# A transformer trunk on eight cores: first loads in one queue in the order of need, the first three tiles in sequence through w_in, squares added on VectorE, memory's norm later

### What is the reference?

```python
def layer(x, ...):
    h = rmsnorm(x, g_mix)
    u = h @ w_in                                  # 1024 -> 512 (a) + 512 (val) + 512 (gate)
    glu = val * jax.nn.sigmoid(gate)
    ya = pool_mixer(concat([pool_hist, a]), ...)  # means over 2/4/8/16 rows minus the token, linear map
    yb = conv_mixer(concat([conv_hist, glu]), ...)  # depthwise width 31, LayerNorm over channels, silu
    x = x + concat([ya, yb]) @ w_out
    x = x + cross_attn(rmsnorm(x, g_attn), mk, mv, w_q, w_o)  # mk, mv = rmsnorm(mem, g_mem) @ w_k, w_v
    h = rmsnorm(x, g_ffn)
    x = x + (silu(h @ w_gate) * (h @ w_up)) @ w_down
    return x, a_ext[:, -15:], g_ext[:, -30:]
# d_model 1024, prompt 2048 rows per core, 16 sample rows per core, 256 memory rows, d_ff 2816; final rmsnorm
```

### What does the change do?

All first loads but the constants go through GpSimd's queue, in the order x0, w_in 0 and 1, x1, w_in 2 and 3, x2, w_in 4 and 5, x3, the conv state, memory, the pool state, with no wait between them. Tiles 0, 1 and 2 go through w_in one after the other. The squares of tiles 0 and 1 are added up on VectorE instead of in PSUM by eight matmuls, and ScalarE, not VectorE, writes x times gain for these two tiles. The sum for tile 2 is taken behind its second pair instead of its third. The adding up of memory's squares moves from GpSimd to VectorE, and memory's norm behind the pairs of tile 3. A first small activation with no other use comes before the first squares. GpSimd's later loads wait for other events. The diff, with context cut:

```diff
-GATES = [(0, 0), (0, 1), (1, 0), (1, 1), (0, 2), (1, 2), (0, 3), (1, 3)] + [(t, j) for t in (2, 3, 4) for j in range(4)]
+GATES = [(t, j) for t in range(5) for j in range(4)]
...
-    if key in (("n1", 0), ("n1", 1)):
-        return "sums"
-    return "addg" if key == ("mem", 0) or key == ("n3", 2) or key[0] == "n2" and key[1] else "addv"
+    return "addg" if key == ("n3", 2) or key[0] == "n2" and key[1] else "addv"
...
-    before = [k for k in NORMS[:NORMS.index(key)] if acc_of(k) == acc_of(key) and adder(k) != "sums"]
+    before = [k for k in NORMS[:NORMS.index(key)] if acc_of(k) == acc_of(key)]
     return before[-1] if before else None
...
                 b = bank_for("lnv", *key)
-                if adder(key) == "sums":
-                    for k in range(8):
-                        e.wait_ge(*S.at("sq", *key, k))
-                        e.matmul(out=bank(b)[:, 0:n], lhsT=onesf, rhs=sq[:, k % 2, 0:n], start=(k == 0), stop=(k == 7)).then_inc(
-                            *S.up("sums", *key, k))
-                    return
                 e.wait_ge(*S.at(adder(key), *key, 7))
...
                     if j == 0:
-                        e.wait_ge(*S.at("h", "n1", t, k))
+                        e.wait_ge(*(S.at("h_late2" if t == 2 else "h_late", t, k) if late(t) else S.at("h", "n1", t, k)))
                     i = e.matmul(out=bank(b)[:, 0:n], lhsT=w_in[:, 2 * j, k, :], rhs=rhs[k], start=(k == 0), stop=(k == 7))
...
             e.wait_ge(*S.at("onesf"))
-            norm_sum(("n1", 0))
-            w_in_pair(0, 0)
-            w_in_pair(0, 1)
-            norm_sum(("n1", 1))
-            w_in_pair(1, 0)
-            w_in_pair(1, 1)
-            for j in (2, 3):
-                w_in_pair(0, j)
-                w_in_pair(1, j)
-            for j in range(4):
-                w_in_pair(2, j)
-                if j == 2:
-                    norm_sum(("n1", 2))
+            for t in range(3):
+                for j in range(4):
+                    w_in_pair(t, j)
+                    if j == 1:
+                        norm_sum(("n1", t))
             w_in_a(0)
...
             conv(0)
-            norm_sum(("mem", 0))
             for j in range(4):
...
             w_in_a(2)
+            norm_sum(("mem", 0))
             conv(1, (0, 1))
...
                     if k >= 2:
-                        e.wait_ge(*S.at(adder(key), *key, k - 2 if adder(key) == "sums" else max(k - 2, 1)))
+                        e.wait_ge(*S.at(adder(key), *key, max(k - 2, 1)))
                     elif key in NORM_BEFORE:
...
                     e.activation(out=sq[:, k % 2, 0:n], in_=src[:, k, c0:c0 + n], func=AF.Square).then_inc(*S.up("sq", *key, k))
+                    if key in (("n1", 0), ("n1", 1)):
+                        e.activation(out=H[:, k, c0:c0 + n], in_=X[:, k, c0:c0 + n], func=AF.Copy, scale=col(C_GMIX + k)
+                                     ).then_inc(*S.up("h_late", key[1], k))
...
                         s = s.rearrange("p (i x) -> p i x", i=2)
-                if adder(key) == "sums":
-                    e.wait_ge(*S.at("sums", *key, 7))
-                else:
-                    e.wait_ge(*S.at("sum", *key))
+                e.wait_ge(*S.at("sum", *key))
                 e.activation(out=r, in_=s, func=AF.Ln, scale=1.0 / D, bias=epsc).then_inc(
...
             e.wait_ge(*S.at("con"))
+            e.activation(out=sq[:, 0, 0:1], in_=con[:, C_EPS:C_EPS + 1], func=AF.Square).then_inc(*S.up("table"))
+            e.wait_ge(*S.at("table"))
             squares(("n1", 0), 0, 8, [("x0",)])
             norm_rstd(("n1", 0))
-            squares(("n1", 1), 0, 8, [("x1",)])
             sigmoid(0, 0)
+            sigmoid(0, 1)
+            squares(("n1", 1), 0, 4, [("x1",)])
+            sigmoid(0, 2)
+            squares(("n1", 1), 4, 8, [])
+            sigmoid(0, 3)
             norm_rstd(("n1", 1))
-            sigmoid(0, 1)
-            for i in range(2, 8):
-                sigmoid(*GATES[i])
+            sigmoid(1, 0)
+            sigmoid(1, 1)
             squares(("n1", 2), 0, 4, [("x2a",)])
+            sigmoid(1, 2)
             e.wait_ge(*S.at("x2b"))
             squares(("n1", 2), 4, 8, [])
+            sigmoid(1, 3)
             norm_rstd(("n1", 2))
...
             norm_rstd(("n1", 3))
-            squares(("mem", 0), 0, 8, [("mem",)])
             conv_copy(0)
-            norm_rstd(("mem", 0))
             conv_sample()
...
             ln_silu(0)
+            squares(("mem", 0), 0, 4, [("mem",)])
             sigmoid(3, 2)
             ln_silu(1)
+            squares(("mem", 0), 4, 8, [])
             sigmoid(3, 3)
+            norm_rstd(("mem", 0))
             conv_copy(1, (0, 1))
...
-            def h_late(t):
-                c0, n = TILES[t]
-                for k in range(8):
-                    if t < 2 and k == 0:
-                        e.wait_ge(*S.at("x%d" % t))
-                    if t == 2 and k % 4 == 0:
+            def h_late(ks):
+                c0, n = TILES[2]
+                for k in ks:
+                    if k % 4 == 0:
                         e.wait_ge(*S.at("x2%s" % "ab"[k // 4]))
                     e.tensor_scalar(out=H[:, k, c0:c0 + n], in0=X[:, k, c0:c0 + n], scalar1=col(C_GMIX + k), scalar2=None,
-                                    op0=ALU.mult).then_inc(*S.up("h", "n1", t, k))
+                                    op0=ALU.mult).then_inc(*S.up("h_late2", 2, k))
...
             e.tensor_tensor(out=pbs, in0=col(C_PB, 4), in1=col(C_PS, 4), op=ALU.mult).then_inc(*S.up("pbs"))
-            h_late(0)
-            h_late(1)
+            chunk_adds(e, S, ("n1", 0), 1, 8)
             gate(0, 0)
-            for i in range(1, 8):
-                gate(*GATES[i])
-                glu(*GATES[i - 1])
-            glu(1, 3)
-            h_late(2)
-            chunk_adds(e, S, ("n1", 2), 1, 8)
-            gate(2, 0)
-            gate(2, 1)
-            glu(2, 0)
-            chunk_adds(e, S, ("n1", 3), 1, 4)
-            gate(2, 2)
-            glu(2, 1)
-            chunk_adds(e, S, ("n1", 3), 4, 8)
-            gate(2, 3)
-            glu(2, 2)
-            glu(2, 3)
+            for t in range(3):
+                gate(t, 1)
+                glu(t, 0)
+                if t == 1:
+                    h_late(range(4))
+                chunk_adds(e, S, ("n1", t + 1), 1, 4)
+                gate(t, 2)
+                glu(t, 1)
+                if t == 1:
+                    h_late(range(4, 8))
+                chunk_adds(e, S, ("n1", t + 1), 4, 8)
+                gate(t, 3)
+                glu(t, 2)
+                glu(t, 3)
+                if t < 2:
+                    gate(t + 1, 0)
             a_late(0)
...
             h1(3)
-            norm_rows(("mem", 0), C_GMEM, lambda k: mnt[:, k // 2, k % 2, :], src=mem)
             glu(3, 0)
...
             ln_scale(0)
+            chunk_adds(e, S, ("mem", 0), 1, 4)
             glu(3, 2)
             ln_scale(1)
+            chunk_adds(e, S, ("mem", 0), 4, 8)
             glu(3, 3)
             a_late(2)
+            norm_rows(("mem", 0), C_GMEM, lambda k: mnt[:, k // 2, k % 2, :], src=mem)
             out_adds(0, range(4))
...
+            def load_x(t):
+                c0, n = TILES[t]
+                if t < 2:
+                    e.dma_start(out=X[:, :, c0:c0 + n], in_=x_d[:, :, c0:c0 + n]).then_inc(*S.dma("x%d" % t))
+                else:
+                    for i in range(2):
+                        e.dma_start(out=X[:, 4 * i:4 * i + 4, c0:c0 + n], in_=x_d[:, 4 * i:4 * i + 4, c0:c0 + n]).then_inc(
+                            *S.dma("x%d%s" % (t, "ab"[i])))
+            load_x(0)
             load_w_in(0)
+            load_w_in(1)
+            load_x(1)
             e.memset(onesf, 1.0).then_inc(*S.up("onesf"))
...
             e.memset(ones, 1.0).then_inc(*S.up("ones"))
-            e.wait_ge(*S.at("x0"))
-            load_w_in(1)
-            e.wait_ge(*S.at("w_in0"))
             load_w_in(2)
-            e.wait_ge(*S.at("w_in1"))
             load_w_in(3)
-            e.wait_ge(*S.at("w_in3"))
+            load_x(2)
             load_w_in(4)
             load_w_in(5)
+            load_x(3)
+            e.dma_start(out=sc[:, :, 0:30, :], in_=sc_d).then_inc(*S.dma("sc"))
+            e.dma_start(out=mem, in_=mem_d).then_inc(*S.dma("mem"))
+            e.dma_start(out=sp[:, :, 0:15, :], in_=sp_d).then_inc(*S.dma("sp"))
             sample_conv()
-            adds(("mem", 0), 1, 8)
-            e.wait_ge(*S.at("w_in5"))
+            e.wait_ge(*S.at("rc1", 0, 3))
             e.dma_start(out=wmap, in_=wmap_d).then_inc(*S.dma("wmap"))
...
             pooled_sample()
+            windows(0)
+            a_halo(1)
             e.wait_ge(*S.at("h", "mem", 0, 7))
             e.dma_start(out=w_out[:, 4:8], in_=w_out_d[:, 4:8]).then_inc(*S.dma("w_out1"))
-            windows(0)
-            a_halo(1)
             windows(1)
...
             e.dma_start(out=con, in_=con_d).then_inc(*S.dma("con"))
```

(11 more changed lines are left out.)

### What did one profiled run look like?

The page is one execution under the profiler, slowest core; times in us unless marked ns, Lnnn a source line. Parts: engine busy times, 40 slices in busy tenths (PEclk is TensorE's granted clock), DMA queues, the critical chain, the costliest instruction groups (busy, mean ns, idle before and its releaser), DMA issues.

```text
span 992.6 us, 15682 instructions; the slowest of 8 cores (975.4 to 992.6 us)
## 1 busy us (share of the span) xinstructions
PE 872.2 (88%) x5358; PEld 465.1 (47%) x5358; DVE 481.7 (49%) x902; ACT 345.1 (35%) x670; POOL 200.6 (20%) x242
## 2 busy tenths in 40 slices
PE   3767687799998698999899798999999999999973
PEld 1524235344554244444344366544585447644552
DVE  2356564726676365465535243333332334246666
ACT  2433575536636536535422131110111110123442
POOL 1060878544514224401101100100001000000000
PEclk9888898899899899999999999999999999999977
DMA  6893928073699824337734970620006200002222
GB/s 128 178 228 113 143 39 175 2 118 62 126 157 162 151 44 86 51 55 130 127 49 80 151 127 1 113 47 1 1 2 100 60 1 1 1 1 86 85 86 87
DMA packets 35612, 83.16 MB, mean 84 GB/s; under 512 B 3664, under 2 KB 20304, under 8 KB 34640
## 3 DMA queue, kind: packets, MB, share of 16 engines
q0 software_dynamic: 10368, 49.98, 29.9%
q1 hardware_dynamic: 25168, 32.20, 14.0%
HBM read 111.13 MB, written 12.12 MB: 124 GB/s over the span
## 4 chain that ended last, share of the span: by engine, by line
PE 68%; DVE 9%; DMA 8%; ACT 6%; issue 5%; POOL 2%; SPq 1%; DVEq 0%; ACTq 0%; POOLq 0%
PE ps L338 62%; DVE arena L1021 3%; DMA arena<-x 3%; DVE arena L1011 2%; PE ps L372 2%; POOL arena L1011 2%; DMA v_out<-arena 1%; DMA arena<-w_in 1%; PE ps L407 1%; ACT arena L716 1%; DMA arena<-ck 1%; ACT arena L832 1%; PE ps L351 1%; DMA arena<-cv 1%; ACT L729 1%
## 5 line engine op out<-in xcount | busy, mean ns | idle before, releaser
L338 PE MATMUL ps<-arena 128*128 128x512 bf16 (+3 forms) x4184 | 761.9, 343 | 36.8 <-DVE arena L1110 11.8
L338 PEld LDWEIGHTS ps<-arena 128*128 128x128 bf16 x4184 | 405.2, 100 | 384.3 <-issue 86.4
L1330 DVE TENSOR_TENSOR arena<-ps,arena 128x512 bf16<-128x512 f32 (+1 forms) x110 | 64.3, 586 | 214.7 <-PE ps L338 192.7
L963 ACT ACTIVATE arena<-ps 128x512 f32<-128x512 f32 (+1 forms) x110 | 56.1, 513 | 321.5 <-PE ps L338 321.1
L716 ACT ACTIVATE arena<-arena 128x512 f32<-128x512 f32 (+2 forms) x160 | 83.8, 553 | 105.8 <-DVE arena L1011 47.2
L1165 DVE TENSOR_TENSOR arena<-arena,ps 128x512 f32<-128x512 f32 (+1 forms) x160 | 91.5, 583 | 53.8 <-PE ps L338 50.9
L1021 DVE SCALAR_TENSOR_TENSOR arena<-arena 128x512 bf16<-128x512 f32 (+4 forms) x104 | 67.2, 712 | 21.9 <-ACT arena L732 21.9
L1011 DVE TENSOR_TENSOR arena<-arena 128x512 f32<-128x512 f32 (+1 forms) x91 | 60.9, 670 | 34.6 <-ACT arena L716 25.6
L372 PE MATMUL ps<-arena 128*128 128x512 bf16 (+1 forms) x160 | 40.5, 393 | 20.2 <-DVE arena L1110 6.7
L1011 POOL TENSOR_TENSOR arena<-arena 128x512 f32<-128x512 f32 (+1 forms) x35 | 42.1, 1203 | 68.9 <-ACT arena L716 55.5
L1490 POOL DMA_DIRECT2D arena<-w_ffn x22 | 11.7, 547 | 215.5 <-PE ps L338 206.0
(11 more groups left out here) (121 smaller groups left out, 478.3 us busy)
## 6 DMA issues: line engine op xcount, KB each, us to landing
arena<-w_ffn POOLq DMA_DIRECT2D x22, 768.0 KB, 13.0
arena<-arena SPq DMA_DIRECT2D x32, 270.0 KB, 12.8
arena<-ck POOLq DMA_DIRECT2D x16, 512.0 KB, 6.4
arena<-cv POOLq DMA_DIRECT2D x16, 512.0 KB, 6.4
y<-arena SPq DMA_DIRECT2D x6, 1024.0 KB, 4.2
arena<-x SPq DMA_DIRECT2D x4, 1024.0 KB, 13.6
arena<-w_in POOLq DMA_DIRECT2D x6, 512.0 KB, 11.0
arena<-x SPq DMA_DIRECT2D x2, 1056.0 KB, 15.0
```

The source lines that it names most:

```text
L338: ins = e.matmul(out=out, lhsT=l, rhs=r, start=(i == 0), stop=(i == n - 1))
L963: e.activation(out=fsg[:, i_step % 2, 0:n], in_=bank(B_("silu", bk, t, j))[:, 0:n], func=AF.Silu).then_inc(*S.up("silu", bk, t, j))
L1330: e.tensor_tensor(out=inter[i_tile % 2][:, j, 0:n], in0=bank(B_("inter", bk, t, j))[:, 0:n], in1=fsg[:, i_step % 2, 0:n], op=ALU.mult).the ...
```

### How fast was the old version?

| | us |
|---|---|
| time, median of 3 runs (range) | 988.5 (987.2 to 990.42) |
| time of the profiled execution | 994.1 |
| its span, slowest core (core 1; cores 975.4 to 992.6) | 992.6 |
| TensorE busy | 872.2 (88%) |
| VectorE busy | 481.7 (49%) |
| ScalarE busy | 345.1 (35%) |
| GpSimd busy | 200.6 (20%) |
| busy of TensorE in 40 slices of 24.8 us, in tenths | 3767687799998698999899798999999999999973 |
| mean granted TensorE clock of core 1 | 0.944 |

### What did the forecast say?

Up to the first convolution, input arrival and short cross-engine chains were taken as the bound, not TensorE. Arrival 6 to 8, late scale 5, memory 5, less 4, gives 12 to 14 us: 975 us, 8 in 10 between 964 and 987.

### What happened to the run time?

The edit cost 0.64% of the run time.

The changed kernel took 995.29 us (median of 6 runs) beside 988.91 us for the kernel before in the same comparison; the ratio of the times is 1.0064, with a 95% interval of 1.0042 to 1.0085. It is slower by 0.64%, where a gain of 12 to 14 us was forecast.

A forecast was written before the change was run, and what follows sets the result against it.

The forecast's parts named there:

- earlier data: Before the first convolution: loads without waits bring the third tile's data 6 to 8 us sooner, and w_in pairs start earlier.
- the late scale: Third tile: taking its sum ahead of its third pair removes most of TensorE's 6.01 us wait, counted as 5 us.
- memory's wait: TensorE's 4.85 us idle for memory's sum of squares goes when the norm moves out of the way, counted as 5 us.
- added VectorE work: Seven memory sums, under 5 us, and a memory normalisation ahead of the output additions: 4 us given back.
- the fifth tile's load shifts with the rest: This 14.52 us load follows the third tile's pooling-column copies, so it shifts too; TensorE is nearly full behind it, gain lasts.
- The other side named: One slow queue lands the fourth tile late, VectorE's additions wait and hold back gating: about 996 us; slower overall 0.13.

### Why was the prediction wrong?

The prediction was 975 us, faster; the kernel became slower, from 988.91 to 995.29 us.

**The main cause: a load that hangs on memory's norm.** The step that failed counted moving memory's norm behind the fourth tile as a gain of 5 us, with VectorE time as its only price. But the second half of w_out is loaded over memory's buffer and so waits for the last instruction of that norm. In the kernel before the load was issued at 115.35 us, landed 16.1 us later and was needed at 156.6 us: it had 25 us to spare. In the changed kernel it was issued 36 us later, at 151.77 us, took 17.1 us, and the products that need it come at 157 us. TensorE waited 12.06 us for it, with 64 matmuls, worth 7.3 us, left that the kernel before had run by then. Three runs show it from three sides. With the changed kernel's norm put back in its place, and so the load early again, the time was 991.06 us, 1.0013 times that of the kernel before (0.999 to 1.0037). With the changed kernel without that load, the first half of w_out used twice, it was 990.2 us (1.0005, 0.9985 to 1.0024). And the kernel before with nothing changed but this load, issued at 150 instead of 115 us, took 999.36 us (1.0092, 1.0066 to 1.0119).

That explains why the kernel became slower, and not yet why it did not become faster: without the late load it only draws level with the kernel before. So the other terms of the forecast, 6 to 8 us for earlier data, 5 for the late scale and 5 for memory's wait, less 4 for added VectorE work, brought nothing together either. They follow one by one.

**"The gain lasts, since the fifth tile's load shifts with the rest."** This load waits until the third tile's pooling columns are copied out, and was expected to come sooner with them. It did not shift: it was issued at 147.95 us, as before (147.88), and by the median over the eight cores at 147.0 against 146.4 us. VectorE copies these columns out right behind the fourth tile's last gated product, which came no sooner, as the next paragraph shows. And the load now shared the DMA engines with the load of w_out: it took 19.6 us to land, against 14.52 us before and 14.38 us in the run without the w_out load (16.2 to 21.3 us over the eight cores, against 11.3 to 14.8 before). The Trainium skill (Trainium Kernel Development and Optimization, Key Constraints) says that transfers issued from different engines' queues run on the same 16 DMA engines and interleave; the two loads, from SyncE's and GpSimd's queues, agree. On the slowest core of the changed kernel this delay of x cost TensorE nothing by itself: from w_out's arrival at 169.09 us to 192.8 us, past the sum of the fifth tile's squares, the timeline lists no idle time.

**"Memory's norm out of the way gives 4.85 us."** The wait vanished ahead of the fourth tile's pairs. A wait of 2.61 us for the same sum came back behind them, and inside them the lead was used up. There ScalarE's sigmoids set the pace, since VectorE's products wait for them, and memory's squares were put in front of the last two, four chunks each. The timeline of ScalarE and VectorE after:

```profile
138.27 2.10 ACT L784 ACTIVATE arena<-arena 128x264 bf16<-128x264 f32 x4
140.28 0.71 ACT L700 ACTIVATE arena<-arena 128x256 f32<-128x256 f32 x2
141.30 0.42 ACT L700 ACTIVATE arena<-arena 128x256 f32<-128x256 f32 x1 [0.32 <-DVE arena L1005]
141.90 0.42 ACT L700 ACTIVATE arena<-arena 128x256 f32<-128x256 f32 x1 [0.18 <-DVE arena L1005]
142.33 1.28 ACT L728 ACT_TABLE_LOAD   x1
143.63 0.60 ACT L728 ACTIVATE arena<-ps 128x512 f32<-128x512 f32 x1
144.40 0.18 DVE L1096 COPY arena<-arena 128x30 bf16<-128x30 bf16 x1 [1.40 <-ACT arena L728]
144.68 0.69 DVE L1102 TENSOR_TENSOR arena<-ps,arena 128x512 bf16<-128x512 f32 x1
```

The squares are the three lines of L700, the last sigmoid is the second line of L728, and the product is the last line. In the kernel before the same sigmoid starts at 143.56 us. The product behind the first sigmoid of this tile came 4.4 us sooner (117.02 against 121.42 us), the one behind the last at the same time (144.68 against 144.62). The price was counted on VectorE, with under 5 us, and not on ScalarE, where the squares now stand in the way of the sigmoids.

**"The third tile's data 6 to 8 us sooner."** The data did come sooner, by somewhat less: on the slowest core the two halves of the third tile's x landed at 33.6 and 39.2 us, against 39.2 and 43.5 us before. But the third tile's products began only 1.9 us sooner, 2.4 us by the median over the eight cores, and the first convolution only 0.7 us by that median. A likely reason, not tested by itself: in sequence, each of the first two tiles goes alone through sum, Ln and Exp, gate scaling, table load and sigmoid, where with tiles 0 and 1 alternating one tile's products can fill the other's chain. With the new loads and the old order of computing the third tile started 4.3 us sooner by the median, the first convolution 4.2 us sooner, and the kernel took 987.17 us (0.9971, 0.9952 to 0.999). With the new loads and the new order, and memory's norm in its old place, it took 991.06 us. So, by the medians, the loads gained about 3 us and the rest of the new front gave about 4 back. Which of its parts (sequence, additions on VectorE, copies on ScalarE, earlier sum) cost how much was not separated.

**"The late scale's wait of 6.01 us mostly goes."** The sum came earlier, 64.36 instead of 67.87 us, and the wait stayed, at 6.09 us. It has another end now. The lines of SyncE and VectorE after:

```profile
55.82 10.26 SPq L1617 DMA_DIRECT2D arena<-arena  x8
...
75.53 0.18 DVE L1096 COPY arena<-arena 128x30 bf16<-128x30 bf16 x1 [3.70 <-DMA arena<-arena]
75.82 0.69 DVE L1102 TENSOR_TENSOR arena<-ps,arena 128x512 bf16<-128x512 f32 x1
```

The third tile's first gated product, and the small copy ahead of it, overwrite a buffer out of which the first four of these eight transfers still copy the shifted rows of tiles 0 and 1. The four start when tile 1 is through its second pair, at 55.82 us in sequence and at 47.12 us when the tiles alternate; the last of them, issued at 58.0 us, took 17.5 us to land. So VectorE, 3.70 us early, waited for the copies instead. On seven of the eight cores it waits there, for 3.2 to 9.2 us, and in the kernel before on none.

**The other side named was not the one that came.** The prediction feared a slow queue that brings the fourth tile's x late, for a time of about 996 us. That x did not hold anything up: its last half landed by 54.3 us (43.1 us after the last issue at 11.2), and its squares began only at 71.46 us, waiting for no transfer. That 996 us lies close to the measured 995.29 us is luck.

### What carries over to other kernels?

Before a computation is moved later, list who waits for its last instruction, above all loads into the buffer that it frees, and read from the profile how long each of them has to spare between landing and first use. A load with 25 us to spare lay off every path in the profile before and became the path when it was moved by 36. A gap closed by reordering counts only once the next wait behind it is known: here an in-order engine and a buffer still being copied each took the place of a removed wait within the same stage. And a new order of loads and a new order of computing are best measured apart: here the first gained about 3 us, and the second, with what came with it, gave about 4 back.

### What did the runs show of the hardware that was not expected?

The first load of x was put at the head of its queue, with further loads queued behind it, and took 12.90 us to land (11.0 to 14.5 us over the eight cores); before, issued in another queue beside a slice of w_in, it took 12.35 us (11.9 to 12.5). Being first in the queue did not bring it sooner. The loads as a whole did run more densely: from 10 to 20 us 186 GB/s against 95.

A load of 2 MB from SyncE's queue took 19.6 us to land when one of 1 MB from GpSimd's queue was issued 3.8 us behind it, and 22.86 us when that was issued 0.41 us behind it, against 14.38 and 14.52 us in the two kernels without such a neighbour. Over the eight cores these are 16.2 to 21.3, 17.2 to 22.9, and 11.3 to 15.9 us.
